# Sums of squares by float32r products, and gate sums without scaled rows, in the delta stage of a fused two-block kernel

**Profile.** One profiled execution on the slowest core, in us unless ns is written; L12 is line 12 of the kernel. 1 busy time (PEld: TensorE's weight loads), 2 busy tenths in 40 slices (PEclk: granted clock), 3 DMA queues, 4 the chain that ended last, 5 costly groups with the idle time before them and its releaser, 6 DMA issues.

```text
span 1283.6 us, 20615 instructions
## 1 busy us (share of the span) xinstructions
PE 1252.5 (98%) x8902; PEld 1166.7 (91%) x8902; DVE 814.0 (63%) x976; ACT 605.8 (47%) x702; POOL 158.2 (12%) x128
## 2 busy tenths in 40 slices
PE   8999999999999999999899999999999999999997
PEld 8877999998999899998889999999998899999996
DVE  6367855557655875556698348743877775555556
ACT  4565444335635534333576547544833643333331
POOL 8400400001400030000302200030100050000000
PEclk9999999999999999999999999999999999999999
DMA  9704565553652465558474236562655465555550
GB/s 260 191 34 131 193 234 181 183 194 120 209 165 95 167 230 196 181 183 163 101 173 103 85 99 145 116 98 55 226 198 166 156 204 176 187 196 175 187 197 33
DMA packets 148220, 205.02 MB, mean 160 GB/s; under 512 B 13603, under 2 KB 117778, under 8 KB 148130
## 3 DMA queue, kind: packets, MB, share of 16 engines
q1 hardware_dynamic: 145906, 195.80, 51.4%
q0 software_dynamic: 2224, 7.90, 1.8%
HBM read 202.63 MB, written 1.05 MB: 159 GB/s over the span
## 4 chain that ended last, share of the span: by engine, by line
PE 81%; DVE 8%; ACT 4%; DMA 4%; SPq 2%; issue 1%; DVEq 0%; ACTq 0%
PE PS L385 37%; PE PS L390 18%; PE PS L513 6%; PE PS L456 2%; DMA ring<-in_w_in 2%; DVE w_lo L1161 2%; ACT w_hi L1768 2%; PE PS L992 1%; PE PS L394 1%; PE PS L396 1%; PE PS L395 1%; PE PS L1005 1%; SPq L2335 1%; DMA ring<-in_a_w_in 1%; PE PS L475 1%
## 5 line engine op out<-in xcount | busy, mean ns | idle before, releaser
L1161 DVE TENSOR_TENSOR w_lo<-ring,w_hi 128x2048 fp32r<-128x2048 f32 x182 | 429.7, 2366 | 202.9 <-ACT w_hi L1768 202.8
L1768 ACT ACTIVATE w_hi<-ring 128x2048 fp32r<-128x2048 f32 x182 | 347.6, 1912 | 243.6 <-PE PS L390 225.4
L385 PE MATMUL PS<-x_hi,w_hi 128*128 128x256 f32 x1168 | 284.1, 284 | 0.2 <-DVE x_lo L1665 0.2
L385 PE MATMUL PS<-x_lo,w_hi 128*128 128x256 f32 x1168 | 283.5, 283 | 0.0
L385 PEld LDWEIGHTS PS<-x_hi,w_hi 128*128 128x128 f32 x1168 | 223.9, 192 | 3.4 <-issue 1.5
L385 PEld LDWEIGHTS PS<-x_lo,w_hi 128*128 128x128 f32 x1168 | 224.3, 192 | 1.6
L1780 ACT ACTIVATE AR<-PS 128x512 f32<-128x512 f32 (+1 forms) x152 | 84.7, 588 | 284.3 <-PE PS L390 176.4
L390 PE MATMUL PS<-x_hi,w_lo 128*128 128x256 f32 x1184 | 154.4, 283 | 0.2 <-DVE w_lo L1287 0.2
L385 PE MATMUL PS<-w_hi,o_hi 128*128 128x512 f32 x384 | 150.4, 392 | 0.8 <-DVE o_lo L1405 0.8
L385 PE MATMUL PS<-w_hi,o_lo 128*128 128x512 f32 x384 | 150.1, 391 | 0.0
L390 PEld LDWEIGHTS PS<-x_hi,w_lo 128*128 128x128 f32 x1184 | 147.5, 192 | 0.4 <-DVE w_lo L1287 0.4
(11 more groups left out here) (409 smaller groups left out, 1850.0 us busy)
## 6 DMA issues: line engine op xcount, KB each, us to landing
ring<-in_mlp_w SPq DMA_DIRECT2D x64, 1024.0 KB, 5.3
ring<-in_w_in SPq DMA_DIRECT2D x32, 1024.0 KB, 8.4
ring<-in_expert_w_gate SPq DMA_DIRECT2D x16, 1024.0 KB, 5.4
ring<-in_expert_w_up SPq DMA_DIRECT2D x16, 1024.0 KB, 5.4
ring<-in_expert_w_down SPq DMA_DIRECT2D x16, 1024.0 KB, 4.9
ring<-in_c_w_in SPq DMA_DIRECT2D x12, 1024.0 KB, 5.4
ring<-in_a_w_in SPq DMA_DIRECT2D x4, 1024.0 KB, 8.8
ring<-in_c_w_out SPq DMA_DIRECT2D x4, 1024.0 KB, 4.9
```

Source lines behind the costliest of these rows:

```text
L385: mm(out, a, b, start=first and i == 0, stop=False, skip_group_check=True)
L1161: v.tensor_tensor(w_lo[:, m % PARTS], ring[:, index[split[m]] % RING], w_hi[:, m % PARTS].bitcast(F32), ALU.subtract)\
L1768: a(w_hi[:, m % PARTS], ring[:, index[split[m]] % RING], ACT.Copy).then_inc(S("hi_split"), 1)
```

**Old kernel.**

- median of 3 runs: 1282.84 us (1280.67 to 1287.43)
- the profiled execution: 1285.38 us, of which the span is 1283.6 us
- PE busy: 1252.5 us, 98% of the span
- DVE busy: 814.0 us, 63%
- ACT busy: 605.8 us, 47%
- POOL busy: 158.2 us, 12%
- transfers: 205.02 MB, mean 160 GB/s

**Reference program.**

```
q = l2_normalize(to_heads(q)) * (DN_HEAD_DIM ** -0.5)   # x * rsqrt(sum(x*x) + eps)
k = l2_normalize(to_heads(k))
g = -jnp.exp(a_log) * jax.nn.softplus(a + dt_bias)
g_cum = jnp.cumsum(g, axis=-1)                          # within chunks of 64 tokens
...
decay = exp(g_cum[t] - g_cum[s]) where t >= s           # used in a_mat and qk
...
o = gated_delta_rule(q, k, v, g, beta)
o = o * lax.rsqrt(jnp.mean(o * o, axis=-1, keepdims=True) + NORM_EPS) * dn_norm_g
o = o * jax.nn.silu(z)
```

**Patch.** Two things are computed in another way. The sums of squares: ACT squares as before, then also rounds the square to float32r into a free part of `o_hi`; DVE subtracts to get the low half into `o_lo`; PE adds up two float32r products with ones in place of one float32 product. PE's sums now wait for DVE (`dn_squares`, `qk_squares`), and DVE waits for ACT (the same names with `_hi`). The gate sums: the scaled rows on DVE fall away; the gate column itself, read 128 times over, is the stationary operand, and `tri` moves through it, one product for each head.

```diff
@@ tiles
+        ones_r = sb("ones_r", [P, P], F32R)
@@ PE
             def gate_sums(hb):
                 for t in range(TT):
-                    pe.wait_ge(S("gate_rows"), hb * TT + t + 1)
                     ps = claim(pe, ("GB", hb, t), nxt())
-                    ins = mm(ps, ones[:], s_M[:, 4 * t:4 * t + 4].rearrange("p h t -> p (h t)"), start=True, stop=True)
+                    for h in range(4):
+                        ins = mm(ps[:, h * P:(h + 1) * P], s_sc[:, 1, t, 4 * hb + h:4 * hb + h + 1].broadcast_to([P, P]), tri[:], start=True, stop=True)
                     close(ins, ("GB", hb, t))
             def norm_sums(what, hb, j, count, squares, banks=8):
                 pe.wait_ge(S(squares), count * hb + j + 1)
                 ps = claim(pe, (what, hb, j), nxt(0, banks))
-                ins = mm(ps, ones[:], s_sq[:, j % 2].rearrange("p a b -> p (a b)"), start=True, stop=True)
+                k = 4 + 2 * (j % 2)
+                mm(ps, ones_r[:], flat(o_hi[:, k:k + 2]), start=True, stop=False)
+                ins = mm(ps, ones_r[:], flat(o_lo[:, k:k + 2]), start=False, stop=True)
                 close(ins, (what, hb, j))
@@ DVE
-            def gate_rows(hb):
...
+            def squares_low(count, hb, n, sums):
+                k = 4 + 2 * (n % 2)
+                ve.wait_ge(S(sums + "_hi"), count * hb + n + 1)
+                v.tensor_tensor(flat(o_lo[:, k:k + 2]), flat(s_sq[:, n % 2]), flat(o_hi[:, k:k + 2]).bitcast(F32), ALU.subtract)\
+                    .then_inc(S(sums), 1)
             def gated(hb):
+                for n in range(2):
+                    squares_low(2, hb, n, "dn_squares")
                 split_ahead(pieces_for[("dn", hb, 0)], 1)
...
-                for n in range(6):
+                for n in range(4):
                     convolve(n)
+                for n in range(2):
+                    squares_low(4, hb, n, "qk_squares")
+                convolve(4)
+                for n in (2, 3):
+                    squares_low(4, hb, n, "qk_squares")
+                convolve(5)
@@ ACT
             def squares(what, hb, n, src, sums):
...
-                a(flat(s_sq[:, n % 2]), flat(src), ACT.Square).then_inc(S(sums), 1)
+                k = 4 + 2 * (n % 2)
+                after(a(flat(s_sq[:, n % 2]), flat(src), ACT.Square))
+                a(flat(o_hi[:, k:k + 2]), flat(s_sq[:, n % 2]), ACT.Copy).then_inc(S(sums + "_hi"), 1)
```

More of the change, by code:

```diff
@@ L173, in build @@
         s_o, s_on = s_q, s_k
-        s_Bl, s_M = carve(1024, TT, 4, P), carve(2048, 8, P)
+        s_Bl = carve(1024, TT, 4, P)
         s_WT = s_Bl
@@ L1265, in _ @@
             v.memset(rows, 0.0).then_inc(S("rows_zero"), 1)
-            v.memset(ones[:], 1.0)
+            after(v.memset(ones[:], 1.0))
+            v.tensor_copy(ones_r[:], ones[:])
             v.memset(cst[:, 0:1], LN_EPS)
@@ L1482, in _ @@
             v.scalar_tensor_tensor(g_, y_, -1.0, adt[:, 0:1].broadcast_to([P, TT, 8]), ALU.mult, ALU.mult).then_inc(S("dn_gates"), 1)
-            def gate_rows(hb):
-                for t in range(TT):
-                    v.tensor_tensor(s_M[:, 4 * t:4 * t + 4], tri[:].unsqueeze(1).broadcast_to([P, 4, P]),
-                                    g_[:, t, 4 * hb:4 * hb + 4].unsqueeze(2).broadcast_to([P, 4, P]), ALU.mult).then_inc(S("gate_rows"), 1)
+            def squares_low(count, hb, n, sums):
[3 more added lines that the diff above has]
+                    .then_inc(S(sums), 1)
             def gated(hb):
+                for n in range(2):
+                    squares_low(2, hb, n, "dn_squares")
                 split_ahead(pieces_for[("dn", hb, 0)], 1)
@@ L1507, in _ @@
             ve.wait_ge(S("dn_gates"), 1)
-            gate_rows(0)
             ps = bank("gc", 0)
@@ L1516, in _ @@
                     v.memset(s_raw[:, :, :, 0:3], 0.0).then_inc(S("raw_pad"), 1)
-                    gate_rows(1)
                     gated(0)
```

**After the run.** Slower: a run takes 1.0% more time than it did.

The changed kernel took 1296.53 us (median of 4 runs, 1295.24 to 1298.34) against 1283.03 us for the kernel before on the same chip (4 runs, 1280.67 to 1287.43). The ratio is 1.0103, with a 95% interval of 1.008 to 1.0126: 13.5 us slower (10 to 16 us by the interval). The profiled execution has a span of 1293.5 us and a mean granted clock of 0.993.

A forecast was written before the change was run, and what follows sets the result against it. PE was taken to bound the kernel (81% of the chain that ended last). Terms 5.5 + 8.8 - 0.8 = 13.5 us on the median 1282.84 gave 1296.3 us, range 1289.5 to 1300.5.

The forecast's parts named there:

- The products and the gate sums: PE's own work: twelve sums save 4.6 us, gate sums add 0.4; 4.2 us less if nothing else happened.
- Place A: First half, sums of q: PE waits 5.4 us for subtractions behind convolve(3); plus 5.5 us, without slow clock plus 4.1.
- the slow clock: After PE's wait in the first half, granted clock 0.56 for 3.4 us, a loss of 1.4 us.
- Place B: The turn between halves: PE waits 4.3 us for the q piece's split (w_lo) and loses 5.1 us.
- Place C: Second half, sums of q: PE waits some 3.4 us for subtractions; with the turn, plus 8.8 us at the head products.
- the slow stretch behind it is there before too: Second half, behind PE's wait for ACT's logarithm: the half-clock stretch already existed, so no extra loss was counted there.
- Place D: Last sums: subtractions are done before PE comes, so no wait, minus 0.8 us.
- The clock did not stay up: Rival: clock stays up at the three waits, plus 9.4 us, 1292.2 us; chance 0.16, shared with one wait missing.
- Nothing in the stage gave the loss back: Rival: transfers run on during PE's waits and later waits fall away, say plus 3, 1286 us; chance 0.06.
- The rival in which the wait at the turn is missing: PE meets the second half's q sums at 792.5, total near 9 us; chance 0.16, shared with clock staying up.

The follow-up runs named there:

- products alone: Kernel before, each delta norm's sum made two float32r products of a constant tile of ones, nothing new waited for; 1283.46 us against 1284.69, ratio 1.0.
- clock kept up: Changed kernel plus unread float32r products ahead of each half's first q sum, keeping PE busy while it waits; 1295.25 us, ratio 1.0092 to the kernel before.
- split first: Changed kernel with DVE splitting the q piece (w_lo) before making the two low halves at the gated stage; 1297.54 us, ratio 1.0114 to the kernel before.
- one product: Changed kernel without low halves, separate roundings and subtractions, ACT writing squares as float32r; 1281.58 us, ratio 0.9983 to the kernel before.
- rounding step alone: Kernel with a single float32r product a sum, plus a float32 square and then ACT's separate rounding, no subtraction; 1287.12 us, ratio 1.0036 to the kernel before.

**Why the prediction was right.**

Predicted were 1296.3 us and +13.5; measured 1296.53 and +13.5. The mechanism is the one forecast: PE waits for DVE's subtractions at A and C and for the split of the q piece at B, with the lengths forecast. That the total agrees to a tenth is luck: two of its terms were off, by +1.4 and -0.9, the marks add up to 14.2, and the interval reaches from 10 to 16 us.

- **The products and the gate sums.** The paces held: 0.23 measured for 0.24, and the gate sums' instructions start 0.11 us apart for 0.12 (the row of sixteen, 1.95 us, less the last one's 0.28, over fifteen). That their saving on PE would be swallowed by the waits was shown beyond what I claimed: products alone gain nothing.
- **Place A, forecast +5.5, measured +6.9.** The wait was 5.27 for 5.4. The term mis-sized is the slow clock: "the granted clock was 0.56 for 3.4 us", taken over from another wait, "a loss of 1.4"; here it was 2.8 by the windows, and 2.3 came back when the clock was kept up.
- **Place B, forecast 4.3 wait and PE 5.1 late, measured 4.12 and 5.1.** It is the split of the q piece that PE waits for, as forecast; with the split moved ahead ("split first") that wait is gone.
- **Place C, forecast +8.8 with B, measured +7.9.** The wait was 3.36 for 3.4. Wrong was "the slow stretch behind it is there before too": behind the wait for the logarithm there was one before (0.56) and none after (1.00 from 817 to 821), though the wait was longer. This takes off 1.4; the 0.5 that came on elsewhere is not traced.
- **Place D, forecast -0.8, measured -0.7.**
- **The rivals.** The clock did not stay up, and no wait was missing. Nothing in the stage gave the loss back. The rival in which the wait at the turn is missing let PE come to the sums of the second half that much earlier and put the total near 9. "Split first" tests it, and there it is wrong: the wait at the sums did grow, to 5.3, but with the slow stretches behind it the third column is 7.7 longer than before, and the marks add up to 13.8.

The Trainium skill's page "TensorE: Matmul & The Clock Gate", section "HAM oscillation", has the cost of a slowed clock paid again between bursts, and the trace agrees behind the new waits at A, B and C (0.50, 0.53 and 0.50 there); but not at each wait, as the one of 3.42 us shows.

Not settled is the wait put down to "issue" between H2 and L: 1.0 us in the kernel before, 2.1 and 2.5 in "one product" and "rounding step alone", none in the others.

**What to carry to other kernels.**

When a product is split into halves, price the steps that make the halves, and above all where they stand in the programs of the engines that make them: here 4.6 us saved on PE, the busiest engine, were worth nothing that could be measured, and two steps of 0.6 us a sum cost 13.5 as placed. Waits on one chain don't add: with all places mended two thirds of the loss went, with the turn alone mended nothing, because the next wait took it over. Before a saving on the busiest engine is counted, look for its next wait, and see whether what ends that wait moves with it.

**What was not expected of the hardware.**

The same wait of PE is followed by half clock in one execution and by full clock in another: 1.94 to 1.96 us for `w_lo` near 634 (half behind it in the kernel before, "split first" and "products alone"; full in the others), 2.81 and 2.82 us at H1 (full in "one product", half in the rounding kernel), 3.42 us for the logarithm (full in the changed kernel, half in "split first" and "clock kept up"). The stretch that followed lasted about 3.4 us at the turn and 5.6 at A. Half of such a stretch is lost, so one to three microseconds come and go with each such wait. How much of the spread of the runs of one kernel this makes isn't shown. In the 23 runs of the kernel before that stand beside "products alone", the fastest (1280.48 us) had a mean granted clock of 0.997 and the slowest (1286.48) one of 0.993; but the runs of "one product" differ by 4.9 us with 0.994 in the fastest and 0.993 in the slowest.
